# Convolution state stored after the last taps, normalisation sums and reciprocals split over partitions, expert logits with stationary weights

### What does this kernel compute?

```python
def rms_norm(x, g):
    y = x * lax.rsqrt(jnp.mean(x * x, axis=-1, keepdims=True) + RMS_EPS)
    return y * g
...
def conformer_conv(h, buf, ...):
    u = h @ pw1_w + pw1_b
    u = u[..., :D] * jax.nn.sigmoid(u[..., D:])
    full = jnp.concatenate([buf, u], axis=1)
    z = <depthwise convolution of full, width 31> + dw_b
    mean = jnp.mean(z, axis=-1, keepdims=True)
    var = jnp.mean(jnp.square(z - mean), axis=-1, keepdims=True)
    zn = (z - mean) * lax.rsqrt(var + LN_EPS) * ln_g + ln_b
    out = jax.nn.silu(zn) @ pw2_w + pw2_b
    return out, full[:, -(CONV_WIDTH - 1):, :]      # the second is the convolution state

def moe_swiglu(h, ...):
    logits = h @ router_w + router_b
    top_v, top_i = lax.top_k(logits, TOP_K)
    gates = jax.nn.softmax(top_v, axis=-1)
    ...
```

### What was edited?

- The two stores of the convolution state are issued by ScalarE after its last tap block instead of before the first.
- The channel sum uses a 32-column ones matrix on four groups of 66 tokens (TQ), each to its own 32 partitions; root and reciprocal run on 66 columns. A matmul with a matrix that has one nonzero row per group then spreads the result to 128 partitions and 264 columns in PSUM bank 3, from where VectorE reads it.
- The router weights become the loaded matrix (32 columns wide, 8 used) and the tokens the moving one; ScalarE copies the result to SBUF, three small matmuls sum the four partition groups and turn it to token-major; VectorE adds the bias. Token-major transposes are interleaved with these steps.

```diff
@@ channel sum, TensorE
                 for z, k in enumerate(blocks):
                     ready(k)
-                    ins = pe.matmul(b[:, 128:128 + T], ones, src[:, k, :], start=(z == 0), stop=(z == NB - 1))
+                    for g in range(4):
+                        ins = pe.matmul(b[32 * g:32 * g + 32, 128:128 + TQ], ones[:, 0:32],
+                                        src[:, k, TQ * g:TQ * g + TQ], start=(z == 0), stop=(z == NB - 1))
                 ins.then_inc(S("norm_sum"), 1)
+            def widened(src, done):
+                for g in range(4):
+                    ins = pe.matmul(bank[3][:, TQ * g:TQ * g + TQ], first_row[:, g:g + 1].to_broadcast([128, 128]), src,
+                                    start=True, stop=True)
+                ins.then_inc(S(done), 1)
+            def norm_widened(i):
+                pe.wait_ge(S("norm_recip"), i)
+                widened(rstd, "norm_wide")
@@ LayerNorm, TensorE
             channel_sum(zz, convolved, [0, 1, 2] + list(range(NV, NB)) + [3, 4])
+            pe.wait_ge(S("ln_mean"), 1)
+            widened(rtmp, "ln_wide")
             channel_sum(scr, lambda k: pe.wait_ge(S("ln_square"), k + 1))
+            pe.wait_ge(S("ln_recip"), 1)
+            widened(rstd, "ln_wide")
@@ router, TensorE
-            for t, (a, b_) in enumerate(TOK):
-                o = bank[0][0:b_ - a, 16 * t:16 * t + NE]
-                for k in range(NB):
-                    if t == 0:
-                        ready(k)
-                    pe.matmul(o, h[:, k, 1 + a:1 + b_], rwt[:, k, :], start=(k == 0), stop=False)
-                ins = pe.matmul(o, ones[0:1, 0:b_ - a], rbr[0:1, :], start=False, stop=True)
+            for k in range(NB):
+                ready(k)
+                g = 32 * (k % 4)
+                ins = pe.matmul(bank[0][g:g + 32, 0:T], rwt[:, k, :], h[:, k, 1:T + 1], start=(k < 4), stop=(k >= 4))
+            ins.then_inc(S("logits_t"), 1)
...
+            token_major(0)
+            pe.wait_ge(S("logits_sb"), 1)
+            for t, (a, b_) in enumerate(TOK):
+                ins = pe.matmul(bank[1][0:b_ - a, 16 * t:16 * t + NE], lgt[:, a:b_], fold[:, 0:NE], start=True, stop=True)
             ins.then_inc(S("logits"), 1)
+            for q in range(1, 4):
+                token_major(q)
@@ convolution, ScalarE
             pwait_taken(act, ("pw1", NB - 1))
-            act.dma_start(io["convp"], upad[:, :, SEQ:SEQ + CW - 1]).then_inc(S("conv_o"), 16)
-            act.dma_start(io["convs"], cbuf[:, :, 1:CW]).then_inc(S("conv_o"), 16)
             table(ACT.Sqrt)
...
             block_out(NB - NV - 1)
+            act.dma_start(io["convp"], upad[:, :, SEQ:SEQ + CW - 1]).then_inc(S("conv_o"), 16)
+            act.dma_start(io["convs"], cbuf[:, :, 1:CW]).then_inc(S("conv_o"), 16)
@@ before the token-major copies, ScalarE
             act.wait_ge(S("conv_o"), 32)
+            act.wait_ge(S("logits_t"), 1)
+            A(lgt, bank[0][:, 0:T], ACT.Copy).then_inc(S("logits_sb"), 1)
@@ norm, VectorE
                 if i > 1:
                     dve.wait_ge(S("norm_root"), i)
-                    link(dve.reciprocal(rstd, rtmp))
+                    dve.reciprocal(rstd, rtmp).then_inc(S("norm_recip"), 1)
+                dve.wait_ge(S("norm_wide"), i)
+                wide_rstd = bank[3][:, 0:T]
```

More of the change, by code:

```diff
@@ L18 @@
 T = SEQ + NS
+TQ = T // 4
 NC = 1 + NS
@@ L105, in build @@
         scr = keep(NB, T)
-        rstd = keep(T)
-        rtmp = keep(T)
+        rstd = keep(TQ)
+        rtmp = keep(TQ)
+        first_row = keep(4)
         gain = keep(NB, NC)
@@ L122, in build @@
         shf = keep(NB, NS)
-        rwt = keep(NB, NE)
+        rwt = csil
+        lgt = scr[:, NB - 1, :]
         rbr = keep(NE)
@@ L213, in build @@
         bank = [ctx.enter_context(nc.psum_tensor(f"bank{n}", [128, 512], F32)) for n in range(8)]
-        SEMS = """czero slots consts masks c_in csil par_in x_in lora_in shift_in conv_in router_in ada_mm ada_row ada_tr ada_ev
-            square norm_sum norm_root hmul hadd hsamp hscaled xx xi kk_sq rk_prod p1_ready expc zeros e_P e_PT
+        SEMS = """czero consts c_in csil par_in x_in lora_in shift_in conv_in router_in ada_mm ada_row ada_tr ada_ev
+            square norm_sum norm_root norm_recip norm_wide hmul hadd hsamp hscaled xx xi kk_sq rk_prod p1_ready expc zeros e_P e_PT
             e_M32 e_M64 e_U1 e_NT e_QBT e_QKT e_U2 e_U3 e_T4 e_U4 e_T5 e_U5 e_U6 e_P2 e_P2T e_P4 e_P4T e_P8
-            e_Btm e_Ktm e_Vtm e_W e_W2 e_X e_SA e_Y e_S0 s_in s_out s_terms s_read s_fold heads_ready
-            gn_square gn_sum gn_root gn_rstd gn_mid gn_out ff_up ff_h x_new glu_gate glu_mm conv_done tap
-            diag conv_mm conv_rot conv_fold conv_ev ln_mean ln_centered ln_square ln_root ln_scaled z_ready logits
+            e_Btm e_Ktm e_Vtm e_W e_W2 e_X e_SA e_Y e_S0 s_in s_out s_terms s_read s_fold
+            gn_square gn_sum gn_root gn_rstd gn_mid gn_out ff_up ff_h x_new logits_t logits_sb glu_gate glu_mm conv_done tap
+            diag conv_mm conv_rot conv_fold conv_ev ln_mean ln_centered ln_square ln_root ln_recip ln_wide ln_scaled z_ready logits
             tokmajor tok_ev ranks_in ranked sel selg gath xe_ev w13 sil hev job y_ev sel_t selt_ev scat
@@ L363, in _ @@
                     sp.dma_start(cbuf[:, :, 0:CW - 1], io["conv"]).then_inc(S("conv_in"), 16)
-                    sp.dma_start(rwt[:, :, :], io["rw"]).then_inc(S("router_in"), 16)
-                    sp.dma_start(rbr[0:1, :], io["rb"]).then_inc(S("router_in"), 16)
+                    sp.dma_start(rwt[:, :, 0:NE], io["rw"]).then_inc(S("router_in"), 16)
+                    sp.dma_start(rbr, io["rb"].to_broadcast([128, NE])).then_inc(S("router_in"), 16)
             last = {s: key for key, w, s in plan}
@@ L490, in _ @@
             folded(3)
+            norm_widened(1)
             ada(4)
@@ L513, in _ @@
             dense("r", lambda m: ("rkv", 4 + m), lambda k: xi[0][:, k, :], range(4))
-            pe.wait_ge(S("masks"), 1)
+            pe.wait_ge(S("consts"), 2)
             pe.wait_ge(S("kk_sq"), 1)
@@ L597, in _ @@
             heads_sum("gnm", yy)
-            pe.wait_ge(S("heads_ready"), 1)
+            pe.wait_ge(S("consts"), 3)
             for n in range(NB):
@@ L609, in _ @@
             channel_sum(scr, squares(2))
+            norm_widened(2)
             def hidden(nm, keyf, count, taken, full, ready):
@@ L638, in _ @@
             channel_sum(scr, squares(3))
+            norm_widened(3)
             hidden("pw1", lambda n: ("pw1", n), NB, "glu_gate", "glu_mm", modulated(3))
@@ L686, in _ @@
             channel_sum(zz, convolved, [0, 1, 2] + list(range(NV, NB)) + [3, 4])
+            pe.wait_ge(S("ln_mean"), 1)
+            widened(rtmp, "ln_wide")
             channel_sum(scr, lambda k: pe.wait_ge(S("ln_square"), k + 1))
+            pe.wait_ge(S("ln_recip"), 1)
+            widened(rstd, "ln_wide")
             dense("pw2", lambda m: ("pw2", m), lambda k: zz[:, k, :], ready=lambda k: pe.wait_ge(S("z_ready"), k + 1))
             channel_sum(scr, squares(4))
+            norm_widened(4)
             pe.wait_ge(S("router_in"), 32)
@@ L695, in _, with token_major @@
             pwait_taken(pe, ("pw2", NB - 2))
-            for t, (a, b_) in enumerate(TOK):
-                o = bank[0][0:b_ - a, 16 * t:16 * t + NE]
-                for k in range(NB):
-                    if t == 0:
-                        ready(k)
-                    pe.matmul(o, h[:, k, 1 + a:1 + b_], rwt[:, k, :], start=(k == 0), stop=False)
-                ins = pe.matmul(o, ones[0:1, 0:b_ - a], rbr[0:1, :], start=False, stop=True)
-            ins.then_inc(S("logits"), 1)
-            for t, (a, b_) in enumerate(TOK):
[L705 to L711, removed]
+            for k in range(NB):
[3 more added lines that the diff above has]
+            ins.then_inc(S("logits_t"), 1)
+            def token_major(q):
+                t, g = q // 2, q % 2
+                a, b_ = TOK[t]
+                wait(pe, "tok_ev", q - 1)
+                for j in range(4):
+                    ins = pe.transpose(bank[2 + q % 2][0:b_ - a, 128 * j:128 * j + 128],
+                                       h[:, 4 * g + j, 1 + a:1 + b_], ident)
+                ins.then_inc(S("tokmajor"), 1)
+            token_major(0)
+            pe.wait_ge(S("logits_sb"), 1)
+            for t, (a, b_) in enumerate(TOK):
+                ins = pe.matmul(bank[1][0:b_ - a, 16 * t:16 * t + NE], lgt[:, a:b_], fold[:, 0:NE], start=True, stop=True)
+            ins.then_inc(S("logits"), 1)
+            for q in range(1, 4):
+                token_major(q)
             pe.wait_ge(S("ranks_in"), 1)
@@ L721, in _ @@
             ins.then_inc(S("ranked"), 1)
+            for q in range(4, 6):
+                token_major(q)
             pe.wait_ge(S("tok_ev"), 6)
@@ L808, in _ @@
             channel_sum(scr, squares(5))
+            norm_widened(5)
         @block.scalar
@@ L854, in root @@
```

(44 more changed lines are left out.)

### What did one profiled run look like?

The page is one execution under the profiler, slowest core; times in us unless marked ns, Lnnn a source line. Parts: engine busy times, 40 slices in busy tenths (PEclk is TensorE's granted clock), DMA queues, the critical chain, the costliest instruction groups (busy, mean ns, idle before and its releaser), DMA issues.

```text
span 1335.3 us, 37579 instructions
## 1 busy us (share of the span) xinstructions
PE 1242.9 (93%) x17520; PEld 978.8 (73%) x17520; DVE 379.3 (28%) x961; ACT 227.3 (17%) x502; POOL 103.4 (8%) x136
## 2 busy tenths in 40 slices
PE   5899988999989899999979969899999999999995
PEld 2487766676747788888858747878777787878884
DVE  1818642232233200000048953412021120202203
ACT  2432122223230200010010131301010010010103
POOL 2000054334300000000020000000000000000000
PEclk8799989999998999999989989599999999999998
DMA  9523347648591844233260684377979779797701
GB/s 385 211 98 122 126 166 295 239 148 314 223 377 74 222 155 138 91 105 128 107 252 1 23 213 185 135 283 293 346 267 344 273 294 333 297 348 281 303 3 35
DMA packets 51728, 274.78 MB, mean 206 GB/s; under 512 B 21874, under 2 KB 22898, under 8 KB 26482
## 3 DMA queue, kind: packets, MB, share of 16 engines
q1 hardware_dynamic: 40754, 266.74, 53.2%
q10 hardware_dynamic: 9536, 1.41, 2.6%
q0 software_dynamic: 1280, 4.20, 0.9%
HBM read 267.74 MB, written 4.58 MB: 204 GB/s over the span
## 4 chain that ended last, share of the span: by engine, by line
PE 89%; DMA 5%; DVE 3%; issue 2%; ACT 1%; DVEq 0%; SPq 0%; ACTq 0%
PE bank L786 19%; PE bank L475 11%; PE bank L744 9%; PE bank L621 8%; PE bank L624 8%; PE bank L568 7%; PE bank L635 6%; DMA arena<-in_ada 5%; PE bank L733 3%; PE bank L441 3%; PE bank L771 2%; PE bank L453 2%; PE bank L659 2%; PE bank L586 1%; PE bank L566 1%
## 5 line engine op out<-in xcount | busy, mean ns | idle before, releaser
L786 PEld LDWEIGHTS bank<-arena 128*64 128x64 f32 x5632 | 239.7, 137 | 37.3 <-issue 35.3
L786 PE MATMUL bank<-arena 128*64 128x96 f32 x5632 | 256.2, 249 | 5.9 <-issue 5.3
L475 PE MATMUL bank<-arena 128*128 128x264 f32 x640 | 151.0, 399 | 3.6 <-ACT arena L987 3.6
L475 PEld LDWEIGHTS bank<-arena 128*128 128x128 f32 x640 | 125.4, 197 | 29.7 <-issue 4.7
L744 PE MATMUL bank<-arena 128*32 128x256 f32 x2112 | 132.2, 383 | 0.8 <-issue 0.6
L621 PE MATMUL bank<-arena 128*128 128x264 f32 x480 | 115.3, 393 | 11.6 <-DVE arena L1084 11.6
L568 PEld LDWEIGHTS bank<-arena 64*64 64x64 f32 x3200 | 99.8, 136 | 21.2 <-issue 15.7
L1414 DVE TENSOR_TENSOR arena<-bank,arena 128x96 f32<-128x96 f32 x88 | 22.7, 258 | 324.3 <-ACT arena L1014 324.3
L568 PE MATMUL bank<-arena 64*64 64x64 f32 x3200 | 105.4, 221 | 10.0 <-issue 5.5
L621 PEld LDWEIGHTS bank<-arena 128*128 128x128 f32 x480 | 92.8, 194 | 29.6 <-issue 12.4
L624 PE MATMUL bank<-arena 128*128 128x264 f32 x480 | 111.9, 385 | 0.0
(11 more groups left out here) (232 smaller groups left out, 1008.7 us busy)
## 6 DMA issues: line engine op xcount, KB each, us to landing
arena<-in_moe SPq DMA_DIRECT2D x88, 1536.0 KB, 8.7
arena<-in_ada SPq DMA_DIRECT2D x56, 1024.0 KB, 8.3
arena<-in_up SPq DMA_DIRECT2D x22, 1024.0 KB, 5.2
arena<-in_rkv SPq DMA_DIRECT2D x12, 1024.0 KB, 5.0
arena<-in_pw SPq DMA_DIRECT2D x12, 1024.0 KB, 7.0
arena<-in_down SPq DMA_DIRECT2D x16, 704.0 KB, 4.0
arena<-in_wo SPq DMA_DIRECT2D x4, 1024.0 KB, 7.2
arena<-in_state POOLq DMA_DIRECT2D x8, 256.0 KB, 5.3
```

The lines of the kernel that those rows point to most:

```text
L475: ins = pe.matmul(b[:, 0:T], w[:, n % 2, k, :], rhs(k), start=(k == 0), stop=(k == NB - 1))
L786: ins = pe.matmul(bank[f % 2][c:c + 64, CAP * o:CAP * o + CAP], w[:, o, k, c:c + 64], h[:, k, 0:CAP], start=(k == 0), stop=(k == NB - 1))
```

### How long did it take before?

| | |
|---|---|
| median of 3 runs | 1340.58 us (1336.83 to 1340.94) |
| the profiled execution's own time | 1337.03 us |
| its span | 1335.3 us |
| TensorE matmul busy | 1242.9 us (93%) |
| VectorE, ScalarE, GpSimd busy | 379.3, 227.3, 103.4 us |
| chain that ended last | 89% TensorE, 5% DMA, 3% VectorE, 2% issue |
| mean granted TensorE clock | 0.958 of full speed |
| granted clock, 835 to 845 us and 845 to 865 us | 0.57 and 0.59 |
| the two state stores, issue to landing | 6.2 us (120 KB), 27.1 us (960 KB) |

### What was expected?

The prediction took a serial chain of TensorE, ScalarE and VectorE to bound the kernel where the change acts. Gains of 9.5, 7.5, 0.5 and 4.5 make 22 us, less 1.5 for the late store: 1320 us, range 1311 to 1331.

### Faster or slower?

Faster: a run takes 1.3% less time than it did.

The changed kernel took 1324.01 us (median of 4 runs, 1316.66 to 1325.73) against 1338.70 us before (4 runs, 1336.06 to 1340.94): ratio 0.9874, 95% interval 0.984 to 0.9908, or 14.7 us less. The profiled execution took 1325.73 us, span 1324.0 us.

A forecast was written before the change was run, and what follows sets the result against it.

The forecast's parts named there:

- The stop inside the taps: Convolution: TensorE's 7.13 us stop is instruction fetch held up behind the state store; issuing it after the taps gains about 9.5 us.
- VectorE's taps bound the sum: Convolution: TensorE would reach the channel sum near 776.5, VectorE ends its taps at 778.1, the sum ends near 779.3.
- The norms give 8 us in all: Normalisations: shorter reciprocals, roots and sums give about 7.5 us over four later RMS norms, 0.5 in the LayerNorm, first 0.
- the hop to TensorE and back: Normalisations: the new hop to TensorE and back was estimated to give back about 0.8 us.
- The router gives 4.5 us: Router: stationary weights end the logits about 3.7 us earlier and some transposes leave the path, 4.5 us of 8.6.
- The late landing costs 1.5 us: Router: ScalarE waits for the late store before copying logits, and the store shares DMA engines with expert weights; 1.5 us off.
- The strongest way to a slower kernel: Expert weights starve the store beyond 860, holding logits, gather and last weights over 25 us: 1346 us; slower overall given 0.03.

### Why was the prediction nearly right?

The main cause of the gain is that a stop of TensorE inside the convolution's taps is gone, 9.9 us in the profile; shorter norms and a shorter router add to it. What kept the gain at 14.7 us, where 20.6 were forecast (1340.6 to 1320), is that the moved store lands late and takes 7.4 us back. The store of the convolution state is 960 KB in runs of 30 floats, which leave as over 8,000 small packets; while they were in flight during the taps, TensorE stopped for 7.13 us, and the trace names nothing that it waited for. Moving the two stores behind the last taps, with nothing else changed, took the kernel from 1341.7 to 1329.2 us; leaving them in place but making the larger one contiguous removed the stop as well and gave 1331.8 us.

The parts do not add up. Norms and router together, with the store in its old place, gave 1322.5 us, 19.2 less and no slower than the whole change (ratio 0.9855 against 0.9874, the intervals overlap). So in the changed kernel the new place of the store brings nothing that the times show: by the rows it saves 8.9 us up to the sum of norm 4 and gives 7.4 back behind it.

That the total came out near the forecast is therefore in part luck. The forecast gave the store's move 8 us net (9.5 - 1.5) and norms and router 12.5 (8 + 4.5). The times give the move, in the changed kernel, -2.5 us, give or take about 6 (an estimate from the two intervals), and norms and router alone 19.2 us (15 to 24): two misses that cancel. The profile with the store put back is only 16.0 us shorter than the one before, and 5.8 of these lie in the experts behind the first, which no part of the change touches, so where the surplus of norms and router lies stays open.

Point by point:

- **The stop inside the taps is an instruction wait behind the store, worth about 9.5 us.** Right as to the store and the size; that it is a wait for instructions is well supported, not shown. From the first tap to the second pointwise product 45.9 us became 36.0, and 35.8 with the store moved alone. Three kernels with the store early and in small packets stopped for 7.1, 8.1 and 9.6 us, five without it did not. In the instruction queue one packet came in the 20 us of the store, taking 2.9 us, against two of 1.0 us each without the store. In each of the three kernels that stopped, a packet of this queue began 2.4 to 4.1 us into the stop and took 2.5 to 3.0 us, and TensorE went on 1.2 to 3.5 us behind its end. Whose packet it was, the trace does not say. The place of the stop agrees: with the new norms ahead of it, it falls 87 matmul records further into the taps, and those norms add 168 records; 255 records are 510 instructions if each has a load and a matmul, or about two blocks of 256. The profile before moved its 2.29 MB of instructions in 140 packets, 16.4 KB each. The Trainium skill, "Runtime: NRT & Kernel Launch", section "Instruction fetch mechanics", says that instructions come in blocks of 16 KiB, 256 instructions each, through a DMA queue of the engine's own, and that this is mostly hidden. The trace agrees with the size of the block; if the stops of 7.1 to 9.6 us are such fetches, it does not agree that they are hidden while small packets fill the engines.
- **VectorE's taps bound the sum once the stop is gone.** Right: the last channel blocks waited 1.75 us for it.
- **The norms give 8 us in all** (2.3 + 0.4 + 2 + 3 for four of them, which is 7.7 and was written as 7.5, and 0.5 for the LayerNorm). Too much by the middle value: alone they gave 6.4 us by the times (2.7 to 10.2, which holds 8), and 2.7 by the rows of the changed kernel. The term that was mis-sized is the hop to TensorE and back, estimated at 0.8 us: from the end of the reciprocal to the first scaling it takes 1.2 us near the full clock (granted 0.90), and 2.1 us in norms 3 and 5 and in the second half of the LayerNorm, where the granted clock was 0.50 and the same eight matmul records took 1.97 to 1.98 us instead of 1.11. There the hop costs more than the 1.23 us that the shorter reciprocal saves; what norm 5 still gains comes from the shorter sum. By the rows of the changed kernel norm 2 gained 1.0 us (12.8 to 11.8, sum to second weight block; 2.3 forecast), norm 3 lost 2.1 (18.1 to 20.3; 0.4 gain forecast), of which 1.4 is the weight block behind it (6.8 us for 5.4), the LayerNorm lost 0.2 (36.0 against 35.8 with the old one, both with the late store; 0.5 gain forecast), norm 4 gained 1.8 (7.5 to 5.7; 2 forecast), and norm 5 gained 2.2 (5.8 to 3.6 from the last square to the scaling; 3 forecast). With the stop still in the taps the LayerNorm gained 2.0. Norm 3 was short of nothing that the change shortens: VectorE's small operations there take 3.0, 3.6 and 2.3 us beside GpSimd's 9.4 us of building tap matrices, before as after, so the root was ready long before the reciprocal began.
- **The router gives 4.5 us.** Somewhat small: 5.3 us, from 23.1 to 17.8 us between the sum of norm 4 and the first gather, both with the store early; by the times it may be more.
- **The late landing costs 1.5 us.** By the rows this is the step that made the total too low. The store was put near 835 us, and it landed just before 835.6; but the logits were ready at 832.4, and the copy of the logits and the token-major copies, with the transposes behind them, queue behind the landing. Before the first gather it took 5.1 us, 2.7 up to the end of the wait and 2.4 behind it, where the granted clock stayed at 0.50; with the late store in few packets it was full there. In the first expert it took 2.3 us, 7.4 in all instead of 1.5. With the late store in few packets the two stretches fell to 17.8 and 61.4 us and the kernel took 1317.1 us. With the wait moved behind the logits' copy only 2.3 of the 5.1 us came back. How the 2.3 us of the first expert come about is open. The last expert weights waited 12.4 us for the landing, but that alone does not cost them: with the store moved and nothing else they waited 13.1 us, and the first expert took 61.6 us. What the rows show is a stop of 1.80 us without a releaser (2.48 with the wait moved; 0.53 with the store put back) and slower matmuls right behind it (granted clock 0.79 from 876 to 884 us).

The strongest way to a slower kernel, the store landing beyond 860 us, did not come: it landed by 835.6.

The forecast took 5.9 us too much off the time. By the rows the landing, 7.4 us for 1.5, is as large as that. The norms add 1.6 to 5.3 us on the same side; the router's 0.8 and the taps' 0.4 stand on the other. The second pointwise product took 1.1 us longer (31.5 against 30.4), but it took 31.3 with an old LayerNorm too and 30.8 with a new one, so this is scatter. The rest, a few us, cannot be told from it either: runs of the changed kernel alone lie between 1316.7 and 1325.7 us.

### What carries over to other kernels?

A store in short runs costs more than its own time: its many packets occupy the DMA engines, and other transfers stand behind it. Here expert weights did (an issue between 799 and 815 us took 22.7 us to land, the median in the kernel before was 9.6), and very likely instructions. Look for a stop with no releaser in a dense stretch of matmuls, and see which store is in flight; then ask who waits for the store's landing before moving it into another stream of transfers, since its landing there can take twice as long (56.5 us for 27.1), and a wait can also cost clock behind it. Two parts of a change that each gain alone need a run with both: here they gained 12.5 and 19.2 us alone, and 14.7 together. A split that shortens an operation of 1.8 us but adds an engine hop has to be priced with the hop at the clock that TensorE has after waiting (2.1 us here, not 1.2).

### What did the runs show of the hardware?

- The same 960 KB from SBUF landed in 27.1 us as 64 runs of 120 bytes per partition and in 7.0 us as one run of 7,680 bytes. The Trainium skill, "DMA: Bandwidth & Descriptors", section "Specifications", gives 512 bytes as the least transfer for line rate; the trace goes the same way, the short runs moved at about 36 GB/s (0.983 MB in 27.1 us) and the long ones at about 140; no run here has runs near 512 bytes.
- Beside the expert weights the small-packet store took 56.5 us to land, and even the 120 KB store 26.4 instead of 6.2 us. Between 799 and 815 us its 4,913 packets held the engines, and the weights moved 0.05 MB.
- Three programs that are identical up to there reached the same point at 752.0, 755.1 and 758.4 us. Part of this is the clock: in five kernels with the same new norm 2, the 16 matmul records behind it took 5.3 to 6.9 us. A gain of 3 us in one stretch of one profile is not a finding.
